# Four of eight cache copies moved from the input projection to the down projection, and a second buffer for the high weights of every second section

### What is the reference?

```python
h = x * (1 + scale1) + shift1
proj = h @ w_in                                  # (576, 1024) @ (1024, 3072): q, k, v of both mixers
...
x = layer_norm(DEEPNORM_ALPHA * x + gate1 * (mixed @ w_o), ln1_g, ln1_b)
u = (x * (1 + scale2) + shift2) @ w_up + b_up    # 5632 columns
...
y = (gelu(a) * g) @ w_down + b_down
# window caches of the sample sequences: 8 of k and 8 of v, about 4 MB each
kk = jnp.concatenate([cwk, k], 1)                # output: kk[:, 8:]
vv = jnp.concatenate([cwv, v], 1)                # output: vv[:, 8:]
```

### What was edited?

The projection keeps four copies (sequences 0 and 1), issued after units 1, 8, 15 and 22. The four copies of sequences 2 and 3 are issued by ScalarE on its own queue during the down projection: two in the first half of the columns, after the third and the eighth group of last rows has been copied, and two in the second half, once the gated tiles 24 and 31 have been split. The up projection's eight copies stay. The high parts of slices 0 to 3 of sections 1, 3 and 5 go to `o_all`, which is unused at that time, so that for slices 0 to 3 the wait is for the section before the last one.

```diff
-COPY_UNIT = {1: (0, "k"), 4: (0, "v"), 8: (1, "k"), 11: (1, "v"), 14: (2, "k"), 18: (2, "v"), 21: (3, "k"), 24: (3, "v")}
+COPY_UNIT = {1: (0, "k"), 8: (0, "v"), 15: (1, "k"), 22: (1, "v")}
...
             high = slot(2 if n < FIRST_LATE else 2 + SLOT_OF[n], ring_r)
+            if n < FIRST_LATE and CHUNKS[n][1] % 2 and k < KT_D // 2:
+                high = o_r[:, :].rearrange("p (k n) -> p k n", k=KT_D // 2)
             return high[:, k, cols], slot(SLOT_OF[n], ring_r)[:, k, cols]
...
+        def move_window(eng, i, which):
+
+            name, dst = (("cache_win_k", "wks"), ("cache_win_v", "wvs"))[which]
+            eng.dma_start(o[dst][0, i, 0:PAST - DS], a[name][0, i, DS:PAST]).then_inc(copied, 16)
...
                 nc.scalar.activation(conv_out(i), bk(6 + i % 2)[0:18, :], ACT.Copy).then_inc(us_a, 1)
+                if i in (2, 7):
+                    move_window(act, 2, i // 7)
+
+            for which, z in enumerate((24, 31)):
+                act.wait_ge(g_split, z)
+                move_window(act, 3, which)
...
                 if k == (c == 0):
                     dve.wait_ge(w_in_slot[SLOT_OF[n]], slot_count(n))
-                if c:
+                if c and k >= KT_D // 2:
                     dve.wait_ge(win_free, 8 * (c - 1) + k + 1)
+                elif c >= 2:
+                    dve.wait_ge(win_free, 8 * (c - 2) + k + 1)
```

More of the change, by code:

```diff
@@ L582, in load_late @@
                 sp.dma_start(late, src[:, :, CH * ch:CH * ch + CH]).then_inc(late_in, 16)
-            def move_window(i, names=(("cache_win_k", "wks"), ("cache_win_v", "wvs"))):
-                for name, dst in names:
-                    sp.dma_start(o[dst][0, i, 0:PAST - DS], a[name][0, i, DS:PAST]).then_inc(copied, 16)
             def flat(ap):
@@ L633, in _ @@
                     i, which = COPY_UNIT[n]
-                    move_window(i, (("cache_win_k", "wks") if which == "k" else ("cache_win_v", "wvs"),))
+                    move_window(sp, i, "kv".index(which))
             sp.wait_ge(page_in, 16)
@@ L707, in _ @@
                     i = n - FIRST_LATE - 4
-                    move_window(4 + i // 2, ((("cache_win_k", "wks"), ("cache_win_v", "wvs"))[i % 2],))
+                    move_window(sp, 4 + i // 2, i % 2)
             load_chunk(FIRST_LATE + 13)
```

### Where does the old version spend its time?

The page is one execution under the profiler, slowest core; times in us unless marked ns, Lnnn a source line. Parts: engine busy times, 40 slices in busy tenths (PEclk is TensorE's granted clock), DMA queues, the critical chain, the costliest instruction groups (busy, mean ns, idle before and its releaser), DMA issues.

```text
span 1175.0 us, 23900 instructions
## 1 busy us (share of the span) xinstructions
PE 1023.7 (87%) x9297; PEld 832.1 (71%) x9297; DVE 827.1 (70%) x1545; ACT 270.8 (23%) x600; POOL 450.5 (38%) x575
## 2 busy tenths in 40 slices
PE   4599989995788888888888969999999999998994
PEld 2377657673566666566676759999999999776873
DVE  1637545644886877888876784676676767999978
ACT  0300000001343433343352032323232323000001
POOL 0423223214243444434406034565566656333323
PEclk8699999998898989898998988999999999999998
DMA  8948799978899999999963151677676622414102
GB/s 299 410 157 312 269 351 365 318 246 266 289 365 368 327 337 368 349 331 331 337 253 127 42 190 47 219 255 277 248 253 250 215 73 75 155 60 147 53 2 80
DMA packets 101030, 276.54 MB, mean 235 GB/s; under 512 B 9608, under 2 KB 33174, under 8 KB 97317
## 3 DMA queue, kind: packets, MB, share of 16 engines
q1 hardware_dynamic: 85701, 223.56, 54.2%
q0 software_dynamic: 15168, 51.39, 12.6%
q10 hardware_dynamic: 48, 0.05, 0.0%
HBM read 264.60 MB, written 76.69 MB: 290 GB/s over the span
## 4 chain that ended last, share of the span: by engine, by line
PE 53%; DVE 16%; issue 15%; DMA 6%; POOL 5%; SPq 2%; POOLq 2%; ACT 1%; ACTq 0%; DVEq 0%; PEldq 0%
PE wide L1723 15%; PE wide L1724 14%; PE wide L1725 14%; DMA ring<-in_w_ada 2%; DVE ring_r L1180 2%; POOLq L480 1%; PE wide L1666 1%; POOL room L509 1%; DVE ht_r L1533 1%; DMA room<-in_w_ada 1%; DVE ring L1260 1%; POOL x_sb L509 1%; POOL x_sb L805 1%; PE wide L1807 1%; DVE ring_r L1179 1%
## 5 line engine op out<-in xcount | busy, mean ns | idle before, releaser
L828 POOL TENSOR_TENSOR ring_r<-ring,ring_r 128x1024 fp32r<-128x1024 f32 x70 | 180.8, 2592 | 232.3 <-DVE ring_r L1139 201.1
L1723 PE MATMUL wide<-x_sb_r,ring_r 128*128 128x288 f32 x704 | 211.1, 300 | 11.4 <-DVE ht_r L1162 8.4
L1724 PE MATMUL wide<-ht_r,ring_r 128*128 128x288 f32 x704 | 209.3, 297 | 0.0
L1725 PE MATMUL wide<-x_sb_r,ring_r 128*128 128x288 f32 x704 | 208.7, 297 | 0.0
L1723 PEld LDWEIGHTS wide<-x_sb_r,ring_r 128*128 128x128 f32 x704 | 133.4, 190 | 14.3 <-issue 14.3
L1260 DVE STREAM_TRANSPOSE ring<-ring 128x512 f32<-128x512 f32 x208 | 129.0, 677 | 12.0 <-DMA ring<-in_cache_k 10.3
L1725 PEld LDWEIGHTS wide<-x_sb_r,ring_r 128*128 128x128 f32 x704 | 134.2, 191 | 0.0
L1724 PEld LDWEIGHTS wide<-ht_r,ring_r 128*128 128x128 f32 x704 | 133.8, 190 | 0.0
L1723 PE MATMUL wide<-ring_r,x_sb_r 128*128 128x512 f32 (+1 forms) x208 | 87.0, 418 | 11.9 <-DVE ht_r L1162 8.7
L1725 PE MATMUL wide<-ring_r,ht_r 128*128 128x512 f32 x216 | 87.2, 404 | 0.0
L1724 PE MATMUL wide<-ring_r,x_sb_r 128*128 128x512 f32 (+1 forms) x208 | 83.7, 402 | 0.0
(11 more groups left out here) (271 smaller groups left out, 2119.4 us busy)
## 6 DMA issues: line engine op xcount, KB each, us to landing
ring<-in_cache_k SPq DMA_DIRECT2D x128, 256.0 KB
out_wks<-in_cache_win_k SPq DMA_DIRECT2D x8, 4080.0 KB, 19.5
out_wvs<-in_cache_win_v SPq DMA_DIRECT2D x8, 4080.0 KB, 19.3
ring<-in_w_up SPq DMA_DIRECT2D x22, 1024.0 KB, 7.6
room<-in_w_ada SPq DMA_DIRECT2D x8, 2048.0 KB, 9.7
ring<-in_cache_win_k SPq DMA_DIRECT2D x16, 1024.0 KB
x_sb<-in_cache_v POOLq DMA_DIRECT2D x60, 256.0 KB, 5.4
room<-in_cache_v POOLq DMA_DIRECT2D x56, 256.0 KB, 5.3
```

What stands on the lines that cost most here:

```text
L828: nc.gpsimd.tensor_tensor(rest, w, high.bitcast(F32), ALU.subtract).then_inc(wl_rest, 1)
L1723: nc.tensor.matmul(out, left[0], right[0], start=first, stop=False)
L1724: nc.tensor.matmul(out, left[0], right[1], start=False, stop=False)
L1725: return nc.tensor.matmul(out, left[1], right[0], start=False, stop=last)
```

### How long did it take before?

| What | Value |
|---|---|
| median of three runs | 1179.2 us |
| profiled execution, its own time | 1176.66 us |
| span of the profiled execution | 1175.0 us |
| TensorE busy with matmuls | 1023.7 us (87%) |
| VectorE busy | 827.1 us (70%) |
| GpSimd busy | 450.5 us (38%) |
| input projection, 58 to 268 us: DMA share by stretch | 0.53 to 1.02 |
| last part of down projection and end, 990 to 1175 us: DMA share | 0.23 |
| same stretch: TensorE, VectorE busy | 160.0, 166.1 us of 185 |
| one cache copy, issue to landing, median | 19.5 us (15.4 to 32.0) |
| issue of the eight copies of the projection | 48.48 to 247.02 us |
| mean granted clock of TensorE | 0.935 |

### What was expected?

TensorE was taken as the bound in both places of the change, seldom made to wait. The terms -3.5 (input projection), -1 (section boundaries) and +2 (down projection) gave about -2.5 us, 1177 us, range 1169 to 1185 us.

### Did it help?

Slower: a run takes 1.1% more time than it did.

The changed kernel takes 1187.84 us (median of 4 runs, 1186.63 to 1194.25 us), the kernel before 1176.63 us in its 4 runs. The ratio is 1.0111, with a 95% interval of 1.0073 to 1.0149: 1.1% slower, some 11 us. The profiled executions have spans of 1185.7 and 1175.0 us, 10.7 us apart, at nearly the same mean clock (0.937 and 0.935). The lines moved by some ten: L1666 of before is L1676 now, L1723 is L1733, L1139 is L1147, L582 is L589, L542 is L549, and both kinds of copy are issued at L527.

What follows compares the result with a forecast made beforehand.

Steps and rivals of the forecast that it cites:

- the term of the input projection: Input projection: without the copy, TensorE's 3.6 us wait shrinks by 2 to 2.5 us, the multiplication by about 1 us.
- The term of the down projection: Down projection: loads beside a copy may take 6 us more, mostly hidden by tiles split in advance; 2 us charged.
- The term of the buffer: Split at the five section boundaries: the new buffer brings little of TensorE's 2.5 us of waits; 1 us gained.
- The scenario given for the other side: Down projection: two or three loads slip 6 us, delaying TensorE about 14 us, less 4.5: 1189 us; over 1% slower: 0.05.

### Why was the prediction wrong?

The prediction was 1177 us, within 1169 to 1185 us, some 2.5 us faster than before, from three terms: 3.5 us gained in the input projection, 1 us gained at the section boundaries, 2 us lost in the down projection. The kernel before took 1176.6 us and the changed one 1187.8 us.

**The main cause.** Two of the rearranged copies, each 4080 KB, were issued some 6 us ahead of a load that the path to the end goes through. In the input projection one copy now goes out 5.8 us ahead of a `w_ada` load in SyncE's queue: the load landed in 16.2 us in place of 9.4, TensorE waited 5.6 us, and the projection ended 7.7 us later. The second copy issued by ScalarE in the down projection, on another queue, went out 6.4 us ahead of the fourth load of down weights and stretched it from 8.1 to 14.7 us, and that half ended 6.0 us later. With both copies shifted in time and the rest of the change kept, the kernel took 1176.67 us, 0.9982 of before; with only the projection's copy put behind its load 1182.59 us (1.0047), with only ScalarE's copy issued earlier 1185.18 us (1.0072).

**The step that failed first: the term of the input projection.** It counted 3.5 us gained, since TensorE's one wait for a transfer (3.6 us, at 150.6 us) was put down in part to a copy issued 4.8 us *behind* the awaited load, which the change takes away. The copy went and the wait stayed, at 3.63 us against 3.65; the load landed in 12.8 us both times, and the multiplication behind it, from which 1 us was counted, took 3.20 us against 3.18. The step that failed is that the copy had shared the DMA engines with the load. It had not: from 139 to 149 us every packet in the trace of before is a small one, none one of the copy. What the load stood behind was the 2048 KB load of `w_in` issued 1.1 us ahead of it, which landed in 7.9 us and which the change leaves in place. A copy behind a load in one queue took nothing from it in these runs. With the copy issued 0.44 us behind, the `w_ada` load landed in 8.9 us and no packet of the copy moved from 236 to 240 us; with the same copy 5.8 us ahead, the load landed in 16.2 us and moved nothing from 235 to 241 us. The Trainium skill, "DMA: Bandwidth & Descriptors", section "Queues, rings and completion order", states such an order: on each DMA engine the descriptors of one queue are taken in ring order. These runs agree, with 8.9 us against 16.2.

**What the term left out.** The prediction looked only at waits that the trace of before showed, and at the copies that went away. It did not go through the new order of issue for the copies that stay. Before, the `w_ada` loads after units 20 and 23 of the projection had their copies after units 21 and 24, behind them; the copy after unit 22 has the load of unit 23 next behind it. The trace of before held what was needed: a copy mostly took 15 to 20 us from issue to landing, units 22 and 23 are some 6 us apart, and the load had 10.5 us from issue to use (233.26 to 243.79 us) for a landing of 9.4. It even held such a pair: the `w_ada` load of unit 16, issued at 174.42 us, had a copy 4.4 us and a load of `w_in` 4.9 us ahead of it and landed in 21.0 us. It did no harm there, as it was first used 23.1 us after its issue.

**The term of the down projection was mis-sized.** It saw that a copy stretches a load, and its size for the load was near: 6 us more for a load beside a copy (13.9 us; the load took 14.7). That was luck, since the 13.9 us come from a load that no copy was near: it was issued right behind two other loads of 2304 KB together in its own queue. The step that failed is the overlap: most of the 6 us was taken to be hidden by tiles split in advance, and 2 us charged. It measured 6.0 us. The fact that it passed over is in the trace of before: VectorE cast the weights of this load 0.02 us after the chain shows them landed (1056.25 + 8.14 = 1064.39, cast at 1064.41), having sat idle 0.72 us for them, so the load had no slack at all and stood in the chain that ended last. "VectorE waits 1.9 us in all" was read as room to spare; but here it meant that the transfer and its reader arrived together, and of the 6.6 us added to the transfer 6.0 us were passed on. Another queue was no protection either: the load's 8.1 us became 14.7 us behind a copy issued 6.4 us earlier on ScalarE's queue. The same section of the Trainium skill says that a DMA engine takes packets in turn from the queues it has work for. The trace agrees, with turns that are equal in number and not in bytes: from 1062 to 1066 us the copy's queue moved 1.76 MB in 27 packets and the load's queue 0.02 MB in 24. Being issued first was no protection on two queues: the next load of down weights, with a copy issued 1 us behind it on ScalarE's queue, landed in 20.4 us where it took 7.8 before. It had the room, as its first use came 24.9 us after its issue.

**The term of the buffer was small, as forecast.** It was put at 1 us gained, since the split starts when VectorE's own order of work lets it and not when the slot is free. TensorE's waits for GpSimd at the boundaries were 2.5 us in five with it and without it; alone it measured 0.9979 of before, with an interval of 0.9959 to 1.0000, which can't tell 1 us from nothing.

The scenario given for the other side (two or three down loads slip by 6 us, 1189 us) came near the time by luck, since only half of its reason was there: one slipped load cost 6.0 us, and the other 7.7 us came from the projection, where a gain had been booked.

### What carries over to other kernels?

Before bulk transfers are moved, write down the new order of issue on each queue and look, for every load whose reader is close to waiting, at what is issued in the copy's landing time ahead of it: a filler of 16 us did no harm directly behind such a load in the same queue, or in a gap between two loads, and cost 6 to 8 us when it went out some 6 us ahead of it, on either queue. On another queue even a copy issued 1 us behind a load made it 12.6 us longer, which only its slack hid. Behind the load it stands ahead of the next one, so that one needs the room. A wait of under a microsecond for a transfer is no sign of slack: here it was a load and a reader that arrived together; slack is the time from the landing to the first use, and must be read load by load. Free DMA share in a stage (0.23 here) says nothing about the few microseconds in which one load must have the engines.

### What did the runs show of the hardware?

Within one queue the transfers were served one after the other. 2048 KB landed in 8.9 us with 4080 KB directly behind them and in 16.2 us with 4080 KB issued 5.8 us ahead, and the later of the two bore the cost: the copy took 20.2 us in the first case and 16.4 us in the second.

On two queues the transfer with the larger packets won, whichever was issued first. The copy has packets of some 65 KB, the load of about 2 KB, and the queues took turns nearly one for one: 43 packets of the copy's queue and 56 of the load's in 8 us, but 2.81 MB against 0.11 MB. With the copy issued 6.4 us ahead, the load went from 8.1 to 14.7 us, while the copy took 14.9 us, like the one that met no load (15.0 us). With the copy issued 1 us behind, the load went from 7.8 to 20.4 us; behind a load in the same queue, a copy left the load at 8.9 us. So moving a filler to another queue gave up the protection that the order within one queue had given. That the size of the packets is the cause is read from these counts; no run changed it.

A wait of TensorE can cost more than its length. Behind the 5.6 us of idleness the sixteen small matmuls ran at a granted clock of 0.50, the lower of the two levels, and took 3.60 us and not 1.90, so that a wait of 5.6 us moved the end of the projection by 7.7 us.
